# The prompt's input projection in three passes over high and low halves

## The diff under test

The prompt's turned tokens get a high and a low half, as the sample's have; the high half lies where the plain values lay, the low half in 8 KB that were free at that time. A prompt's column tile becomes three passes over these halves and the halves of the weights, and waits for the weights' low half rather than for the raw weights. The first two weight tiles are split earlier, on ScalarE behind the second and third rows' roots, on VectorE behind the norms of rows 3 and 4.

```diff
+        hp_split = [region("h_prompt_high", 40, 8, F32R), region("h_prompt_low", 16, 8, F32R)]
...
-        hT_prompt = view(hreg, 16, (KD, L_PROMPT))
+        hT_prompt = [reg[:, :].rearrange("p (k t) -> p k t", k=KD) for reg in hp_split]
...
             def project_prompt(r):
-                pe.wait_ge(w_raw_in[r % W_RAW], 16 * (r // W_RAW + 1))
+                pe.wait_ge(w_lo, r + 1)
                 for k in range(KD):
-                    mm = pe.matmul(bank[2 * (r % 2) + 1][:, 0:L_PROMPT], w_raw[r % W_RAW][:, k, :], hT_prompt[:, k, :],
-                                   start=(k == 0), stop=(k == KD - 1))
+                    for n, (w_part, h_part) in enumerate(((0, 0), (0, 1), (1, 0))):
+                        mm = pe.matmul(bank[2 * (r % 2) + 1][:, 0:L_PROMPT], w_parts[r % 2][w_part][:, k, :],
+                                       hT_prompt[h_part][:, k, :],
+                                       start=(k == 0 and n == 0), stop=(k == KD - 1 and n == 2))
...
                     pe.wait_ge(h_lo, i - 1)
-                    if i - 2 < FIRST_TILE[1]:
-                        pe.wait_ge(h_hi, i - 1)
...
             def h_high(i):
-                i0 = i - FIRST_TILE[1]
-                if i0 < 0:
-                    act.wait_ge(h_turned, 2 * i + 1)
-                    act.copy(hT_prompt[:, 0:4, i * P:(i + 1) * P], cols(4 + 2 * (i % 2), 4, P)).then_inc(h_hi, 1)
-                    return
+                g, t0 = group_of(i), (i - FIRST_TILE[group_of(i)]) * P
                 for half in range(2):
                     act.wait_ge(h_turned, 2 * i + half + 1)
-                    act.copy(hT_sample[0][:, 4 * half:4 * half + 4, i0 * P:(i0 + 1) * P],
+                    act.copy((hT_prompt, hT_sample)[g][0][:, 4 * half:4 * half + 4, t0:t0 + P],
                              cols(4 + 2 * (i % 2) + half, 4, P)).then_inc(h_hi, 1)
...
-                if i in (TILES, TILES + 1):
-                    w_high(i - TILES)
+                if i in (2, 3):
+                    w_high(i - 2)
...
             def h_low_parts(i):
-                i0 = i - FIRST_TILE[1]
-                if i0 < 0:
-                    dve.wait_ge(h_turned, 2 * i + 2)
-                    dve.tensor_copy(hT_prompt[:, 4:8, i * P:(i + 1) * P],
-                                    cols(5 + 2 * (i % 2), 4, P)).then_inc(h_lo, 1)
-                    return
+                g, t0 = group_of(i), (i - FIRST_TILE[group_of(i)]) * P
+                high, low = (hT_prompt, hT_sample)[g]
                 for half in range(2):
-                    dve.wait_ge(h_hi, FIRST_TILE[1] + 2 * i0 + half + 1)
-                    ks, ts = slice(4 * half, 4 * half + 4), slice(i0 * P, (i0 + 1) * P)
-                    ins = dve.tensor_tensor(hT_sample[1][:, ks, ts], cols(4 + 2 * (i % 2) + half, 4, P),
-                                            hT_sample[0][:, ks, ts].bitcast(F32), ALU.subtract)
+                    dve.wait_ge(h_hi, 2 * i + half + 1)
+                    ks, ts = slice(4 * half, 4 * half + 4), slice(t0, t0 + P)
+                    ins = dve.tensor_tensor(low[:, ks, ts], cols(4 + 2 * (i % 2) + half, 4, P),
+                                            high[:, ks, ts].bitcast(F32), ALU.subtract)
                 ins.then_inc(h_lo, 1)
...
                 normed(hrow[i % 2], x_early[:, i, :], N_X + i, gbc[:, :], h_row)
+                if i in (3, 4):
+                    w_low(i - 3)
             h_low_parts(TILES - 2)
-            w_low(0)
             h_low_parts(TILES - 1)
-            w_low(1)
```

## What the kernel has to compute

```python
def encoder_trunk(x, norm_mix_g, w_in, ...):
    h = rms_norm(x, norm_mix_g[l])
    proj = h @ w_in[l]                       # (tokens, 1024) @ (1024, 3072), fp32
    q, k, v, u = jnp.split(proj, [ATTN_WIDTH, 2 * ATTN_WIDTH, 3 * ATTN_WIDTH], axis=-1)
    attn = dilated_attention_mixture(q, k, v, slopes)
    hy = hyena_operator(u, ...)
    mixed = jnp.concatenate([rms_norm(attn, attn_out_g[l]), rms_norm(hy, hyena_out_g[l])], axis=-1)
    x = x + mixed @ w_out[l]
    x = x + expert_choice_ffn(rms_norm(x, norm_ffn_g[l]), w_router[l], w_gate[l], w_up[l], w_down[l])
    return rms_norm(x, final_g)
```

## Baseline

| what | value |
|---|---|
| three runs | 2262.49, 2269.64, 2269.02 us (median 2269.02) |
| span of the profiled execution | 2268.2 us |
| TensorE matmul busy | 2127.5 us (94%) |
| VectorE busy | 1704.6 us (75%) |
| ScalarE busy | 1292.3 us (57%) |
| mean granted TensorE clock | 0.969 of full speed |
| chain that ended last, by engine | PE 88%, DVE 7%, issue 2%, ACT 2% |

### Profiler output for the unedited kernel

How to read it: one execution, slowest core, us unless ns; L and a number is a source line. 1 busy time by engine, 2 the same in 40 slices (tenths; PEclk the granted TensorE clock), 3 DMA queues, 4 the chain that set the end, 5 groups by cost and what they waited for, 6 DMA issues and landing times.

```text
span 2268.2 us, 35111 instructions
## 1 busy us (share of the span) xinstructions
PE 2127.5 (94%) x13524; PEld 1792.0 (79%) x13524; DVE 1704.6 (75%) x1546; ACT 1292.3 (57%) x1252; POOL 180.7 (8%) x117
## 2 busy tenths in 40 slices
PE   6999999896949999999999999999999999999995
PEld 5876885333848888888888898888888888898884
DVE  4345444868357888888888888888888888888885
ACT  3233222012226777777777777777777777777774
POOL 0000000224020011010100101011010100101010
PEclk9999998897969999999999999999999999999998
DMA  6110411012278999999999999999999999999994
GB/s 196 51 38 1 134 48 74 0 46 88 89 246 263 350 353 361 363 360 366 361 365 361 360 365 359 366 360 364 363 360 367 359 368 359 360 367 359 368 360 171
DMA packets 464745, 615.06 MB, mean 271 GB/s; under 512 B 18232, under 2 KB 406712, under 8 KB 464570
## 3 DMA queue, kind: packets, MB, share of 16 engines
q1 hardware_dynamic: 461002, 601.44, 78.3%
q0 software_dynamic: 3696, 12.98, 2.5%
HBM read 598.65 MB, written 15.73 MB: 271 GB/s over the span
## 4 chain that ended last, share of the span: by engine, by line
PE 88%; DVE 7%; issue 2%; ACT 2%; DMA 1%; SPq 0%; DVEq 0%; POOL 0%; POOLq 0%; ACTq 0%
PE bank L805 21%; PE bank L807 21%; PE bank L806 21%; PE bank L541 6%; PE bank L551 4%; PE bank L736 3%; PE bank L577 2%; DVE hreg L1303 2%; PE bank L694 2%; PE bank L596 1%; ACT split_ring L1056 1%; PE bank L830 1%; PE bank L586 1%; DVE areg L1153 1%; DVE wreg L1303 1%
## 5 line engine op out<-in xcount | busy, mean ns | idle before, releaser
L1461 DVE TENSOR_TENSOR split_ring<-breg,split_ring 128x2048 fp32r<-128x2048 f32 x522 | 1196.6, 2292 | 223.9 <-ACT split_ring L1056 222.7
L1056 ACT CAST split_ring<-breg 128x2048 fp32r<-128x2048 f32 x525 | 1005.8, 1916 | 437.2 <-PE bank L807 433.1
L805 PE MATMUL bank<-split_ring,xe_split 128*96 128x256 f32 x2816 | 802.9, 285 | 27.7 <-DVE xe_split L1471 27.7
L807 PE MATMUL bank<-split_ring,xe_split 128*96 128x256 f32 x2816 | 791.0, 281 | 0.0
L806 PE MATMUL bank<-split_ring,xe_split 128*96 128x256 f32 x2816 | 788.9, 280 | 0.0
L805 PEld LDWEIGHTS bank<-split_ring,xe_split 128*96 128x96 f32 x2816 | 458.3, 163 | 30.8 <-issue 28.8
L807 PEld LDWEIGHTS bank<-split_ring,xe_split 128*96 128x96 f32 x2816 | 458.5, 163 | 0.0
L806 PEld LDWEIGHTS bank<-split_ring,xe_split 128*96 128x96 f32 x2816 | 456.8, 162 | 0.0
L805 PE MATMUL bank<-split_ring,ht_split 128*96 128x512 f32 x704 | 278.2, 395 | 0.8 <-DVE ht_split L1477 0.8
L807 PE MATMUL bank<-split_ring,ht_split 128*96 128x512 f32 x704 | 277.0, 394 | 0.0
L806 PE MATMUL bank<-split_ring,ht_split 128*96 128x512 f32 x704 | 276.8, 393 | 0.0
(11 more groups left out here) (193 smaller groups left out, 1787.8 us busy)
## 6 DMA issues: line engine op xcount, KB each, us to landing
breg<-in_w_gate SPq DMA_DIRECT2D x175, 1024.0 KB, 11.3
breg<-in_w_down SPq DMA_DIRECT2D x175, 1024.0 KB, 12.0
breg<-in_w_up SPq DMA_DIRECT2D x175, 1024.0 KB, 13.5
wreg<-in_w_in SPq DMA_DIRECT2D x24, 512.0 KB, 3.8
breg<-in_attn_bias SPq DMA_DIRECT2D x1, 3584.0 KB, 12.7
wreg<-in_w_out SPq DMA_DIRECT2D x3, 1024.0 KB, 7.4
y_rows<-xreg SPq DMA_DIRECT2D x6, 512.0 KB, 2.6
hreg<-y_rows SPq DMA_DIRECT2D x6, 512.0 KB, 7.0
```

The source lines that it names most:

```text
L805: pe.matmul(out, x_hi, w_hi, start=start, stop=False)
L807: return pe.matmul(out, x_lo, w_hi, start=False, stop=stop)
L1056: act.copy(sp_unit[n % SPLIT_RING][0], raw[slot]).then_inc(hi_done, 1)
L1461: dve.tensor_tensor(sp_unit[s][1], raw[later_place(n, e)[0]], sp_unit[s][0].bitcast(F32), ALU.subtract).then_inc(lo_done, 1)
```

## Timing with the edit

New time over old: 0.9938, so faster.

The kernel with the change took 2254.12 us (median of 4 runs, 2250.89 to 2256.43) against 2268.17 us before (median of 4, 2262.49 to 2269.64). The ratio is 0.9938, with a 95% interval of 0.992 to 0.9955. In a later comparison with more runs it was 0.9946 (0.9926 to 0.9967). The profiled execution after has a span of 2249.7 us, 18.5 us less than the one before.

A forecast was written before the change was run, and what follows sets the result against it. The prediction took TensorE to bound the kernel where the change acts, the chain of waits running through its matmuls. 2269.0 - 13.6 (tiles) - 1 (start) = 2254.4 us; predicted 2254.5 us, 8 in 10 between 2248 and 2261 us.

The forecast's parts named there:

- The main cause: Second stretch of projections: a prompt tile costs about 2.83 us instead of 3.45, 0.62 us less; 22 chain tiles give 13.6 us.
- The price of a pass: Prompt projection: an fp32r matmul of 256 columns costs 118 ns, read from the expert stage, with no penalty for 128-column weights.
- The rival, loads that don't overlap: Prompt projection: weight loads of 188 to 190 ns hold passes; tile 4.5 us, kernel about 2292 us; slower by over 0.3%: 0.06.
- The start: Start, first two prompt tiles: matmuls save 1.2 us and subtractions leave the tail; 1 us gained, within 2 us either way.
- the experts' stage only shifts: Expert stage behind the projections: bound by TensorE, it only shifts; no gain or loss was counted.

## Looking back

### Why the prediction came out right in its total, and which of its steps failed

**The main cause.** The prompt's projection is bound by TensorE, and its column tile costs 3.45 us in plain fp32 and 2.87 us in three fp32r passes. The forecast said 2.83 us, 0.62 us less per tile for 22 tiles on the chain of waits, 13.6 us. Measured were 0.58 us less per tile, 0.02 us given back in each turn behind a tile of the second stretch, and 12.4 us between the first sample matmul and the end of the projections. The length of that stretch was the same in all traces of one kernel, within 0.03 us: 326.1 us before, 313.7 us after. With the passes alone put back and all else of the change kept, the kernel took 2270.78 us, 1.0007 of the time before, and this stretch was back at its old length, 326.09 us: the passes are the gain, and nothing else in the change is.

**The price of a pass.** It was taken from the expert stage, where fp32r matmuls of 256 columns start every 118 ns. In the projection they start every 120 ns, so the term was 2% too low. With one pass of three left out a tile fell to 1.92 us, again 120 ns for each matmul. A plain fp32 product of 256 columns shows as two records of 216 ns each on the chain, 432 ns in all; three passes of 120 ns are 360 ns, 0.83 of it. The Trainium skill, page "FP8 and Floating Point Precision", section "TensorE Precision Notes", says that true fp32 goes four times through the array. The trace shows two records a product, so it can't confirm that count; 432 ns divided by four is 108 ns, an estimate, somewhat less than the 120 ns of an fp32r matmul.

**The rival, loads that don't overlap.** The forecast named a way to the other side: a pass of 256 columns held by its weight load would make a tile 4.5 us and the kernel 2292 us. The records of weight loads last 192 ns each, and matmuls, each with a load of its own, started every 120 ns all the same, with two passes as with three. The loads overlap, and the 2292 us didn't come.

**The start: the step that failed.** The forecast said that the start gains 1 us: the prompt's first two column tiles, made there between the turns of the rows, save 1.2 us, and VectorE's subtractions for the weights' halves leave its tail. It became longer: the first sample matmul started at 33.51, 33.87 and 34.06 us in three traces of before, and at 34.56 and 34.62 us in two after, 0.8 us later on average. The forecast had counted VectorE's new subtractions as work and not as waits. Before, VectorE copied its half of a prompt row's columns in 0.69 us with no need of ScalarE. Now it subtracts ScalarE's high half, 1.29 us for a row. In the first trace after it idles 1.96 us for the first row's high half and 1.12 us for the second's, since ScalarE, in the program's order, first squares rows 3 and 4, for whose arrival it waits. The norm of row 3 began at 21.32 and 21.04 us after, and at 19.41, 19.77 and 20.01 us before, 1.45 us later on average. From there to the first sample matmul it took 13.24 and 13.58 us, against 14.05 to 14.10 us before, so this part did gain 0.5 to 0.9 us, near the forecast; what the forecast left out is the delay ahead of it.

With the weight subtractions moved to GpSimd row 3 was still normed at 21.03 us, and the first sample matmul came at 33.93 us, 12.90 us later. So the weights' subtractions explain at most 0.3 to 0.7 us, part of which can be TensorE's clock. That the larger delay comes from splitting the prompt's rows is read from the waits; no run put that splitting back alone.

**Behind the projections.** That the experts' stage only shifts was right: 1711.0 us before and 1711.15 us after from the output projection on. But the forecast had no term for the Hyena stage between the projections and the output projection, and that stage isn't fixed. It took 197.6 us in the first trace before and 190.3 us in the first after, because TensorE's granted clock over its first 20 us was 0.72 in one and 1.00 in the other. So only 11.3 of the 18.5 us between these two spans are the projections. Executions of either kernel lie in two groups some 7 us apart, and the drop of the clock also occurred behind fp32r passes. The Trainium skill, page "TensorE: Matmul & The Clock Gate", section "What's actually happening", says that the number of matmuls that one kernel runs at the lower clock at its start varies from run to run. The changed kernel's start agrees: from 24 to 33 us its granted clock was 0.91 in one trace and 0.83 in the other. The same two traces differ by 1.8 us in the Hyena stage, where the same 16 matmuls took 9.98 us in one and 8.85 us in the other; the three of before agree within 0.1 us there.

**The sum.** The terms forecast 14.6 us. The projections end 11.6 us earlier (359.91 us, the mean of three traces, to 348.31 us, the mean of two). Comparing the shorter group of executions of each kernel gives the same: 2262.49 to 2250.57 us, 11.9 us by their medians; the longer group gives 2269.09 to 2257.63 us, 11.5 us. The medians moved by 14.05 us, as 3 of the 4 executions of before and 2 of the 4 after were of the longer group. That the time of 2254.12 us is so near the forecast of 2254.5 us is luck: this extra of about 2.5 us and a median of before that came out 0.8 us lower stood in for the 1.8 us that the start missed and the 1.2 us that the tiles missed.

### What to carry to other kernels

Price a change of matmul type by the distance of starts of the same shape elsewhere in the trace, and multiply it by the tiles that the chain of waits holds; here that came within 10% (13.6 us forecast, 12.4 us measured). Where a step is split between two engines so that one needs the other's half, count the wait for the other engine's queue and not only the added work. Before two spans are subtracted, cut both at the same marks: a stage that the change doesn't touch can differ by more than half of what the change is worth, here by 7 to 9 us against 11.6 us.

### What the runs showed of the hardware

- An fp32r matmul of 256 columns with 128 columns of weights, each with a weight load of its own, starts every 120 ns. A plain fp32 product of the same shape shows as two matmul records and takes 432 ns (3.45 us / 8), 3.6 times as long, both at a granted clock of 1.00.
- TensorE's clock fell from 2.4 to 1.2 GHz about 2 us behind a wait of only 0.81 us, after some 100 us at full clock and nearly always busy; in both traces of the changed kernel it didn't fall at the same place. Traces with the fall have a Hyena stage 6.5 to 9 us longer.
- In the one trace with two passes, the sample's first matmuls of both stretches ran at granted clocks of 0.75 and 0.69, against 1.00 with three passes, and gave 3.0 of 21.1 us back. Why the clock fell there isn't shown.
